# A mixture-of-experts layer on one core: biases as float32r parts on row halves, and a result tile of its own

## The edit

The result `y` gets a tile of its own, and the wait for the scatter-add moves from the first write of `hid` to the write of `y`. The biases are kept as two float32r parts, rounded value and remainder, instead of three bfloat16 parts. Rows 0 to 63 hold both parts for the first bank of a pair, rows 64 to 127 for the second, so the two products of a pair of banks contract over 64 rows each, in the lower and the upper half. The parts are now made in the output phase by one ScalarE copy (after row tile 2) and two VectorE subtractions (after row tiles 3 and 5), where GpSimd made them before.

```diff
-        (bias_f, bhi), end = m.run(end, [("bias_f", [96, 2 * FF + D], F32), ("bhi", [96, BC], BF16)])
+        (bias_f,), end = m.run(end, [("bias_f", [P, FF + D // 2], F32)])
...
-        (m.bias3, m.logits), end = m.run(KEPT, [("bias3", [96, 2 * FF + D], BF16), ("logits", [P, TX, NE], F32)])
+        (m.bias2, m.logits), end = m.run(KEPT, [("bias2", [P, FF + D // 2], F32R), ("logits", [P, TX, NE], F32)])
...
-                pool.wait_ge(s_bi, 96)
-                for lo in range(0, 2 * FF + D, BC):
-                    cols = slice(lo, lo + BC)
-                    c.done(pool.tensor_copy(bhi[:, :], bias_f[:, cols]))
...
+                    if t == 2:
+                        act.wait_ge(s_bi, 128)
+                        act.activation(m.bias2[:, :], bias_f[:, :], ACT.Copy).then_inc(s_bp, 1)
...
+                    if t in (3, 5):
+                        r = slice(NE * (t - 2), NE * (t - 2) + NE)
+                        dve.wait_ge(s_bp, 1)
+                        c.done(dve.tensor_tensor(m.bias2[r, :], bias_f[r, :], m.bias2[r, :].bitcast(F32), ALU.subtract))
...
-        y = hid
+        y = m.at("y", [P, D], F32, SB0 + 512)
...
-                    def bias(bank, col):
-                        return pe.matmul(PS[:, bank, :], sel[:, :], m.bias3[:, col:col + 512], start=True, stop=False)
+                    def biases(bank, part):
+
+                        for g in range(2):
+                            r = slice(2 * NE * g, 2 * NE * g + 2 * NE)
+                            mm = pe.matmul(PS[:, bank + g, :], sel[r, :], m.bias2[r, 512 * part:512 * part + 512], start=True, stop=False)
+                        return mm
...
-                    bias(G0, 0)
-                    bias(G0 + 1, FF)
+                    biases(G0, 0)
...
-                    bias(G0 + 2, H)
-                    bias(G0 + 3, FF + H)
+                    biases(G0 + 2, 1)
...
-                    bias(DN, 2 * FF)
-                    bias(DN + 1, 2 * FF + 512).then_inc(s_bias, 1)
+                    biases(DN, 2).then_inc(s_bias, 1)
...
-                        if j == 0:
-
-                            dve.wait_ge(s_yf, i + 1)
                         chain.done(dve.tensor_scalar(hj, PS[:, G0 + 2 * j + 1, :], 7.0, -7.0, ALU.min, ALU.max))
...
-                    dve.tensor_copy(sel[:, :], m.esel[:, bass.ds(i + 1, 1)].to_broadcast([96, P])).then_inc(s_sel, 1)
+                    dve.tensor_copy(sel[:, :], m.esel[:, bass.ds(i + 1, 1)].to_broadcast([P, P])).then_inc(s_sel, 1)
...
                     dve.wait_ge(s_used, i * NW + NW)
+                    dve.wait_ge(s_yf, i + 1)
                     dve.scalar_tensor_tensor(out=y.rearrange("p (g n) -> p g n", g=2), in0=PS[:, DN:DN + 2, :], scalar=gcol[:, :],
```

More of the change, by code:

```diff
@@ L1379, in phase_output @@
         xt, x2, h2, catTh, catTl = (x0, x1), (x20, x21), (h20, h21), (ch0, ch1), (cl0, cl1)
-        BC, KEPT = 768, 198176
-        (bias_f, bhi), end = m.run(end, [("bias_f", [96, 2 * FF + D], F32), ("bhi", [96, BC], BF16)])
+        KEPT = 198176
+        (bias_f,), end = m.run(end, [("bias_f", [P, FF + D // 2], F32)])
         assert end <= KEPT, end
-        (m.bias3, m.logits), end = m.run(KEPT, [("bias3", [96, 2 * FF + D], BF16), ("logits", [P, TX, NE], F32)])
+        (m.bias2, m.logits), end = m.run(KEPT, [("bias2", [P, FF + D // 2], F32R), ("logits", [P, TX, NE], F32)])
         assert end <= 205472, end
@@ L1392, in _ @@
             def _(sp):
-                for g in range(3):
-                    sp.dma_start(bias_f[32 * g:32 * g + 32, 0:2 * FF], a["b_gu"].rearrange("l e n -> (l e) n")).then_inc(s_bi, 16)
-                    sp.dma_start(bias_f[32 * g:32 * g + 32, 2 * FF:], a["b_down"].rearrange("l e n -> (l e) n")).then_inc(s_bi, 16)
+                for g in range(4):
+                    r = slice(NE * g, NE * g + NE)
+                    gu, dn = slice(FF * (g // 2), FF * (g // 2) + FF), slice(D // 2 * (g // 2), D // 2 * (g // 2) + D // 2)
+                    sp.dma_start(bias_f[r, 0:FF], a["b_gu"].rearrange("l e n -> (l e) n")[:, gu]).then_inc(s_bi, 16)
+                    sp.dma_start(bias_f[r, FF:], a["b_down"].rearrange("l e n -> (l e) n")[:, dn]).then_inc(s_bi, 16)
                 sp.wait_ge(s_z, 1)
@@ L1412, in _ @@
             def _(pool):
-                c = Chain(pool, s_bp)
                 pool.memset(junk[:, :], 0.0).then_inc(s_z, 1)
@@ L1653, in phase_route @@
         (m.tokens, m.gates, m.table, m.esel), m.free = m.run(205472, [
-            ("tokens", [P, NBLK], I32), ("gates", [P, NBLK], F32), ("table", [P, NBLK + NE + 1], I32), ("esel", [96, NBLK], BF16)])
+            ("tokens", [P, NBLK], I32), ("gates", [P, NBLK], F32), ("table", [P, NBLK + NE + 1], I32), ("esel", [P, NBLK], F32)])
         iota = grid[:, 0:P]
@@ L1760, in _ @@
                 dve.tensor_copy(m.table[:, NBLK + NE:NBLK + NE + 1], b1[:, NE - 1:NE])
-                dve.tensor_scalar(m.esel[:, :], blk[0:96, :], pmod[0:96, :], None, ALU.is_equal)
+                dve.tensor_scalar(m.esel[:, :], blk[:, :], pmod, None, ALU.is_equal)
                 dve.wait_ge(s_tab, 1)
@@ L1795, in phase_experts @@
                            + [("xTh", [P, KD, P], F32R), ("xTl", [P, KD, P], F32R), ("hTh", [P, FF // P, P], F32R),
-                              ("idxg", [P, 1], I32), ("idxs", [P, 1], I32), ("gcol", [P, 1], F32), ("sel", [96, P], BF16)])
+                              ("idxg", [P, 1], I32), ("idxs", [P, 1], I32), ("gcol", [P, 1], F32), ("sel", [P, P], F32R)])
         wh, wl = items[:SLOTS], items[SLOTS:2 * SLOTS]
@@ L2074, in _ @@
                 dve.sem_inc(s_y, 1)
-                dve.tensor_copy(sel[:, :], m.esel[:, 0:1].to_broadcast([96, P])).then_inc(s_sel, 1)
+                dve.tensor_copy(sel[:, :], m.esel[:, 0:1].to_broadcast([P, P])).then_inc(s_sel, 1)
                 keep(xT, 0, 1)
```

## The computation

```python
def expert_block(args):
    xb, e = args
    gu = xb @ w_gu[e] + b_gu[e]
    glu = jnp.minimum(gu[:, :D_FF], SWIGLU_LIMIT)
    lin = jnp.clip(gu[:, D_FF:], -SWIGLU_LIMIT, SWIGLU_LIMIT)
    return (glu * jax.nn.sigmoid(SWIGLU_ALPHA * glu) * (lin + 1)) @ w_down[e] + b_down[e]
...
y = jnp.einsum('tkd,tk->td', y_rows[slot].reshape(T, TOP_K, shp[-1]), gates.astype(h.dtype))
```

## Where the time went without the edit

| what | value |
|---|---|
| median of 3 runs | 2766.16 us (2761.5 to 2774.17) |
| profiled execution: its time, its span | 2768.21 us, 2766.4 us |
| granted clock of TensorE, mean | 0.971 |
| PE, DVE, ACT, POOL busy in the span | 94%, 78%, 58%, 21% |
| `wl` splits on DVE (L2072) | 580 of 2287 ns |
| expert products on PE (L1913) | 53% of the chain that ended last |
| bias products on PE (L1923) | 288 matmuls, 2% of that chain |
| scatter-add `acc_dram<-hid,idxs` (L1880) | 48, 2% of that chain |

### One profiled run, no edit

The page is one execution under the profiler, slowest core; times in us unless marked ns, Lnnn a source line. Parts: engine busy times, 40 slices in busy tenths (PEclk is TensorE's granted clock), DMA queues, the critical chain, the costliest instruction groups (busy, mean ns, idle before and its releaser), DMA issues.

```text
span 2766.4 us, 37400 instructions
## 1 busy us (share of the span) xinstructions
PE 2596.5 (94%) x12442; PEld 1929.3 (70%) x12442; DVE 2159.4 (78%) x2117; ACT 1592.9 (58%) x1625; POOL 569.5 (21%) x472
## 2 busy tenths in 40 slices
PE   4999998999989489999999999999999999999993
PEld 2775564555557367888888888888888887888873
DVE  1114356667656679999999999999999998999995
ACT  1222234444442066777777777777777776777764
POOL 0000041655672011111112111111111112111112
PEclk8999999999989699999999999999999999999997
DMA  7530031000123535542965999587559656959994
GB/s 267 198 115 0 25 87 68 4 7 3 33 66 119 216 118 179 199 166 56 365 198 194 377 376 378 194 313 259 200 200 377 205 201 212 321 195 378 378 329 145
DMA packets 228572, 533.92 MB, mean 193 GB/s; under 512 B 26754, under 2 KB 29219, under 8 KB 227395
## 3 DMA queue, kind: packets, MB, share of 16 engines
q1 hardware_dynamic: 211712, 481.95, 47.8%
q0 software_dynamic: 13968, 50.86, 7.8%
q10 hardware_dynamic: 2834, 0.36, 0.1%
HBM read 494.22 MB, written 38.90 MB: 193 GB/s over the span
## 4 chain that ended last, share of the span: by engine, by line
PE 58%; DMA 2%; DVE 2%; issue 1%; POOL 0%; ACT 0%; DVEq 0%; POOLq 0%; ACTq 0%; SPq 0%
PE PS L1913 53%; PE PS L1906 3%; PE PS L1923 2%; DMA acc_dram<-hid,idxs 2%; DVE wl L2072 1%; DMA rows<-acc_dram 0%; DVE hid L2121 0%; DVE hTl L2065 0%; DVE xTl L2065 0%; DMA xg<-h_dram,idxg 0%; POOL var L1891 0%; DVE hid L2096 0%; ACT sqj L2043 0%; POOL rt L1893 0%; ACT wh L2000 0%
## 5 line engine op out<-in xcount | busy, mean ns | idle before, releaser
L2072 DVE TENSOR_TENSOR wl<-w,wh 128x2048 fp32r<-128x2048 f32 x580 | 1302.2, 2287 | 26.6 <-ACT wh L2000 20.6
L2000 ACT ACTIVATE wh<-w 128x2048 fp32r<-128x2048 f32 x580 | 1111.1, 1916 | 291.7 <-PE PS L1913 291.7
L1913 PE MATMUL PS<-wh,xTh 128*128 128x512 f32 x1536 | 497.9, 405 | 7.8 <-DVE wl L2072 7.8
L1913 PE MATMUL PS<-wl,xTh 128*128 128x512 f32 x1536 | 474.9, 390 | 0.0
L1913 PE MATMUL PS<-wh,xTl 128*128 128x512 f32 x1536 | 474.3, 390 | 0.0
L1880 POOL DMA_INDIRECT acc_dram<-hid,idxs x48 | 154.4, 3218 | 1087.3 <-DVE hid L2121 1087.3
L1913 PEld LDWEIGHTS PS<-wh,xTh 128*128 128x128 f32 x1536 | 285.8, 189 | 72.9 <-DVE wl L2072 9.5
L1913 PEld LDWEIGHTS PS<-wl,xTh 128*128 128x128 f32 x1536 | 288.7, 188 | 61.9
L1913 PEld LDWEIGHTS PS<-wh,xTl 128*128 128x128 f32 x1536 | 288.6, 188 | 61.7
L1913 PE MATMUL PS<-wh,hTh 128*128 128x512 f32 x768 | 261.3, 421 | 4.8 <-DVE hTl L2065 4.8
L1913 PE MATMUL PS<-wh,hTl 128*128 128x512 f32 x768 | 241.0, 395 | 0.0
(11 more groups left out here) (342 smaller groups left out, 2982.0 us busy)
## 6 DMA issues: line engine op xcount, KB each, us to landing
w<-in_w_gu_dram SPq DMA_DIRECT2D x512, 512.0 KB, 9.1
w<-in_w_down_dram SPq DMA_DIRECT2D x128, 1024.0 KB, 7.9
later_wmod<-in_w_mod_dram SPq DMA_DIRECT2D x8, 2048.0 KB, 7.9
wmod<-in_w_mod_dram SPq DMA_DIRECT2D x8, 1024.0 KB, 13.4
w_mixer<-in_w_in_dram SPq DMA_DIRECT2D x8, 512.0 KB, 19.4
x<-in_x_dram SPq DMA_DIRECT2D x8, 512.0 KB, 3.4
rowm<-rowm_dram SPq DMA_DIRECT2D x16, 256.0 KB, 3.2
w_out<-in_w_out_dram SPq DMA_DIRECT2D x1, 4096.0 KB, 13.0
```

The lines of the kernel that those rows point to most:

```text
L1913: mm = pe.matmul(PS[:, bank + g, :], op[:, k, :], ws[slot][:, kk, g, :], start=False, stop=(last and op is xs[1]))
L2000: act.activation(wh[c % SLOTS][:, :], w[c][:, :], ACT.Copy).then_inc(s_hi, 1)
L2072: dve.tensor_tensor(wl[c % SLOTS][:, :], w[c % NW][:, :], wh[c % SLOTS][:, :].bitcast(F32), ALU.subtract).then_inc(s_lo, 1)
```

## Timing with the edit

Change in run time: +0.29%.

| kernel | median, us | runs, us |
|---|---|---|
| before | 2775.86 | 2758.83 to 2817.38 (42) |
| changed | 2783.44 | 2778.25 to 2786.57 (42) |

The ratio of the changed kernel to the one before is 1.0029, with a 95% interval of 1.0017 to 1.004: slower, by less than 0.5%. The profiled executions have spans of 2766.4 us before and 2782.0 us after. The runs of before spread over 59 us, those of the changed kernel over 8 us.

The account below looks back on a forecast made before the run. TensorE was taken to bound the expert loop. From 2766 us, 24 for overlapped bias pairs and 9 for scatter waits came off, 1 for bias preparation went on: 2734; 2 us put back made 2736 us, range 2718 to 2762.

Parts of the forecast that it names:

- The size of a pair: Expert loop's bias products: overlapping 64-row halves cut a pair from 0.45 to about 0.28 us, 24 us over 48 blocks.
- The slower end that was named: Bias pairs: switching full-row and half-row products drains TensorE, 0.2 us more a pair, about 2786 us; chance 0.09 (over 0.5% slower).
- The scatter waits: Expert loop: long scatters hold the hidden tile, TensorE loses 2.97 and 3.13 us; separate result tile removes 9 us in all.
- The other terms: VectorE's slack of about 2 us a block, 2 us put back; bias preparation in the output stage, about 1 us more.

Follow-up runs that it names:

- the later set of runs: The unaltered changed kernel, the bias part alone and the kernel before, measured on one chip; changed kernel 2782.59 us against 2761.4 before, ratio 1.0069.

## Review

### Why the prediction was wrong

**The main cause.** Going from products on all 128 rows to products on 64 rows and back costs TensorE about 0.42 us each time. With three bias pairs in each of 48 blocks this outweighs what overlapping saves, and the kernel took 2783.44 us where 2736 were forecast. The block grew from 36.10 to 36.63 us. So a visit to the 64-row products costs, with what it takes from the products around it, a third of this growth more than the 0.455 us of the old pair: 0.63 us. One overlapped pair streams for about 0.21 us of that; this is an estimate, from the 0.21 us by which each pair grew when both of its products were put on one half. So each pair gained about 0.24 us from the overlap and lost about 0.42 at the two changes of row size; 0.18 us net, 144 times, is 26 us. With products of the same data on all 128 rows the block went from 36.63 back to 36.07 us. With two of the three pairs issued together, so that the row size changes four times in a block and not six, it went to 36.17 us and the kernel to 2760.72 us.

**How the loss arises.** In the steady loop the weights of a product are loaded under the products before it. At the bias pair they were not: no load ran for 0.36 us in front of the pair and for 0.24 us behind it, and each time the load began together with the product that needed it. The Trainium skill's page "TensorEngine Tiling (Array Packing)", in its section on tiling modes (Key Properties), says that changing the tiling mode, and not just the tile, drains TensorE. The trace agrees, and the experiments put the price at 0.42 us for a way in and out. Not every change of the row count has this price: the kernel before put bfloat16 bias products on 96 rows between products on 128, its selector was also loaded late (0.26 us without a load in front of the pair), and the six products around and in the pair took the usual 1.37 us, where they took 1.56 in the changed kernel.

**The size of a pair.** This is the step that failed. The forecast took an overlapped pair at 0.28 us, a gain of 24 us in all: the old 0.45 us times 0.6, the ratio in the mLSTM stage of eight 64-row products (0.65 us until the next step starts) to eight full-row ones (1.09 us). Measured, the pair costs 0.63 us, so the gain of 24 us was a loss of about 25. The overlap itself was real, and larger than forecast: an overlapped pair streams for 0.21 us, and without the overlap the kernel took 2811.73 us. What the sum put at nothing is the 0.42 us for the change of row size. The ratio could not be carried over, for two reasons that are argued and not tested. One visit there holds eight products, so entry and exit are spread over more of them than the two here. And those products do not go by their columns: the full-row ones start 0.136 us apart on average for 129 columns, where, as an estimate from this loop's 0.227 us for 512, the columns alone would take 0.057.

**The slower end that was named.** The prediction gave it as TensorE drained by switching between full-row and half-row products, 0.2 us more a pair and 2786 us in all. That is what happened: 0.18 us a pair and 2783.44 us. The size of it was right, and the chance of 0.09 for a time over 0.5% slower was too low: in the later set of runs the whole change was 0.69% slower. In the main comparison, where the kernel before took 2775.86 us and not the 2766 that the forecast started from, it was 0.29%. The kernel before had no 64-row products in the loop, so six changes of row size a block were certain to be added, and the sum had no term for them.

**The scatter waits.** The forecast of 9 us for the separate result tile holds for the profiled execution of before: TensorE fell short by 8.7 us in three windows, and by nothing in the same windows of the changed kernel, one of which also holds a long scatter. But it is no fixed sum. In a set of runs where the kernel before took 2758.88 us, the separate tile alone took 2758.46 us, ratio 0.9994 (0.9983 to 1.0004). With the bias part alone the kernel took 2783.56 us, and with both parts 2782.59, so the tile was worth 1 us or less there. In the main comparison the runs of before reach up to 2817.38 us, and the slowdown is smaller. That long scatters lengthen the execution was seen in one trace of the kernel before; that they are what lengthens its other runs is not shown.

**The other terms.** VectorE did not become the limit: TensorE stays busy for 100 of 100 us and VectorE for 94.79. The bias preparation on other engines, put at 1 us, can't be told from the variation: the first gather of the experts starts at 968.56 us before and at 970.08 us after, but at 970.93 us in the kernel with the old preparation and the separate tile, and at 965.00 us in a second execution of the changed kernel.

### What to carry to other kernels

Before putting small products on part of the rows, compare the time that overlap saves with the change of row size on the way in and out: here 0.24 us against 0.42 us for a single pair. Put such pairs side by side or leave them at full rows; two pairs together only about broke even here (a block of 36.17 us against 36.10 before), and no run put more than two together. Where TensorE is shown busy for the whole stretch, read its time from the distance between starts and from the block's period, and look at the products beside the changed ones; the loss here did not show as idle time. A wait that stands in a few places of one trace is worth what those places cost in the runs that are compared, not a fixed sum.

### What was not expected of the hardware

A scatter-add takes GpSimd 2.85 us to issue in most blocks, but 7.25 us in four of the 48 of the kernel before, three of which held TensorE up, and 9.45 us or more in 15 of the 48 of the kernel with its float32r bias products on all 128 rows. From issue to landing one of these took 17.05 us, where the median of that kernel's scatters is 11.2. VectorE ran the same four weight splits, 8.89 us in all, beside long and short ones alike. One thing points to them: the splits start 2.20 us apart (four of 2.29 us in 8.89 us), and every longer issue in these two traces is 2.85 us plus one, two or three times 2.20: 5.05, 7.25 and about 9.46 us. The 17.05 us one is issued until 1.48 us after the last of its four splits, and in the last block, where only two splits run, the one of 5.05 us until 1.46 us after the second. That a split holds up the issue is argued from these lengths and not tested, and why it happens in some blocks only stays open. The separate result tile does not take TensorE out of their reach altogether: in that kernel, which has it, the gather behind the long scatters came late, and TensorE's weight loads waited 13.9 us in all for gathered rows.
